# A two-layer hybrid encoder kernel: PSUM bank order of the FFN, order of VectorE's work, and one operation moved from GpSimd to VectorE

### What is the reference?

```python
D_MODEL, SEQ, DEPTH, N_HEADS, HEAD_DIM = 1024, 512, 2, 4, 64
for l in range(DEPTH):
    h = rmsnorm(x, norm_mix[l])
    proj = h @ w_in[l]
    # qa..aa: gated DeltaNet, qb kb vb: differential attention, xc gc: RG-LRU, qd..lrd: GLA
    ...
    o_a = gated_deltanet(qa, ka, va, ga, ba, aa, ...)   # conv + silu of q, k, v; chunks of 64;
                                                        # triangular solve (1 + a_kk)^-1 per chunk
    o_b = diff_attention(qb, kb, vb, ...)
    o_c = rglru_block(xc, gc, ...)
    o_d = gla(qd, kd, vd, rd, lrd, ...)                 # state update per chunk
    x = x + concatenate([o_a, o_b, o_c, o_d]) @ w_out[l]
    h = rmsnorm(x, norm_ffn[l])
    if l % 2 == 0:
        x = x + (silu(h @ w_gate) * (h @ w_up)) @ w_down      # D_FF = 2816
    else:
        x = x + moe_swiglu(h, ...)                            # top 2 of 8 experts, D_FF_EXPERT = 3584
return rmsnorm(x, norm_final)
```

### Which lines change?

`Banks.loop` takes the bank at which the loop starts, and the FFN loop starts at the bank that is next in the rotation behind the transposes of its normalisation, instead of bank 0. In `residual`, the scalings of the first three tiles for the FFN's normalisation stand ahead of the additions of the fourth tile; `norm` does only the fourth. In `project`, the GLA scan (which evicts the updates) stands ahead of the convolutions of q. In the first level of the inverse, the difference of identity and masked tile is computed by VectorE instead of GpSimd.

```diff
@@ class Banks
-    def loop(self, keys, outer=None):
+    def loop(self, keys, first):
 
         per, place = [0] * NBANK, {}
         for i, k in enumerate(keys):
-            b = i % NBANK
+            b = (first + i) % NBANK
             per[b] += 1
             place[k] = (b, per[b])
         return place, per
@@ build
-    ffn_place, ffn_per = bk.loop([(g, w) for g in range(2)
-                                  for w in ["g0", "u0", "g1", "u1"] + [f"y{i}" for i in range(8)]])
     ffn_base = None
@@
         bk.take(*[("nT", l, "f", d) for d in range(KD)])
         if l == 0:
+            ffn_first = bk.next % NBANK
+            ffn_place, ffn_per = bk.loop([(g, w) for g in range(2)
+                                          for w in ["g0", "u0", "g1", "u1"] + [f"y{i}" for i in range(8)]], ffn_first)
             ffn_base = list(bk.count)
             ffn_trips = FT // 4
             bk.count = [c + ffn_trips * n for c, n in zip(bk.count, ffn_per)]
-            bk.next = 0
+            bk.next = ffn_first
@@ GpSimd, levels of the inverse
                     nc.gpsimd.tensor_tensor(lt, AT[:, :, t * P:(t + 1) * P],
                                             lv[:, n, None, :].to_broadcast([P, H, P]), ALU.mult).then_inc(sem("mask_lt"), 1)
-                    if n == 0:
-                        pool.wait_ge(sem("mask_lt"), of_layer(l, "mask_lt", k + 1))
-                        nc.gpsimd.tensor_tensor(TT[:, t, :].rearrange("p (h w) -> p h w", h=H), idb, lt,
-                                                ALU.subtract).then_inc(sem("tt0"), 1)
@@ VectorE
+        def scaled(l, w, src, dst, i):
+            dve.wait_ge(sem("rstd"), 2 * nth_norm(l, w) + (1 if i < NT - 1 else 2))
+            v.tensor_scalar(dst[:, i, :], src[:, i, :], rst[:, i:i + 1], None, ALU.mult).then_inc(sem("xn"), 1)
+
         def norm(l, w, src, dst):
-            for i in range(NT):
-                dve.wait_ge(sem("rstd"), 2 * nth_norm(l, w) + (1 if i < NT - 1 else 2))
-                v.tensor_scalar(dst[:, i, :], src[:, i, :], rst[:, i:i + 1], None, ALU.mult).then_inc(sem("xn"), 1)
+            for i in range(NT - 1 if w == "f" else 0, NT):
+                scaled(l, w, src, dst, i)
@@ project
             conv_a(l, "k0", "k1")
             gla_scores(l)
-            conv_a(l, "q0", "q1")
             gla_scan(l)
-            conv_a(l, "v0", "v1")
+            conv_a(l, "q0", "q1", "v0", "v1")
             gdn_decay(l)
@@ gdn, levels of the inverse
                     if n == 0:
+                        dve.wait_ge(sem("mask_lt"), of_layer(l, "mask_lt", t + 1))
+                        v.tensor_tensor(TT[:, t, :].rearrange("p (h w) -> p h w", h=H),
+                                        ident[:, None, :].to_broadcast([P, H, P]),
+                                        LT[t % 2].rearrange("p (h w) -> p h w", h=H), ALU.subtract).then_inc(sem("tt0"), 1)
                         u = use(("p", l, 0, t))
@@ residual
             for i in range(NT):
+                if i == NT - 1:
+                    for t in range(NT - 1):
+                        scaled(l, "f", X, XN, t)
                 for n in range(2):
                     evacuated(dve, use(("wc", l, i, n)))
                     add_part(l, "wo", i, n)
```

### Where does the old version spend its time?

How to read it: one execution, slowest core, us unless ns; L and a number is a source line. 1 busy time by engine, 2 the same in 40 slices (tenths; PEclk the granted TensorE clock), 3 DMA queues, 4 the chain that set the end, 5 groups by cost and what they waited for, 6 DMA issues and landing times.

```text
span 2503.6 us, 37881 instructions
## 1 busy us (share of the span) xinstructions
PE 2321.7 (93%) x13936; PEld 2004.1 (80%) x13937; DVE 1563.3 (62%) x1916; ACT 1147.1 (46%) x1495; POOL 248.5 (10%) x152
## 2 busy tenths in 40 slices
PE   8999989999998999988898997999998999989894
PEld 6778646888887777744898997999898999988893
DVE  3576554444542485464786664444886768878886
ACT  3422233221213432232775553434776557777674
POOL 3544100000002444201000000000000000000001
PEclk9999999999999999999999998999999999999997
DMA  5215593222203212003896784555897778989896
GB/s 185 90 34 208 197 308 135 101 100 88 84 12 110 85 50 85 34 1 134 301 352 257 271 282 154 186 199 207 291 353 276 281 284 318 353 308 353 313 349 224
DMA packets 89928, 497.70 MB, mean 199 GB/s; under 512 B 9024, under 2 KB 9296, under 8 KB 56944
## 3 DMA queue, kind: packets, MB, share of 16 engines
q1 hardware_dynamic: 85632, 481.48, 53.5%
q0 software_dynamic: 2304, 8.39, 0.9%
q10 hardware_dynamic: 1920, 6.82, 0.8%
HBM read 480.13 MB, written 51.45 MB: 212 GB/s over the span
## 4 chain that ended last, share of the span: by engine, by line
issue 53%; PE 36%; DVE 7%; POOL 2%; ACT 2%; DMA 1%; POOLq 0%; DVEq 0%; SPq 0%; ACTq 0%
PE ps L694 7%; PE ps L695 7%; PE ps L696 7%; PE ps L1043 4%; PE ps L910 3%; PE ps L893 2%; DVE MIX L1823 1%; PE ps L1001 1%; PE ps L680 1%; DMA X<-in_x 1%; POOL M L1741 1%; DVE M L2124 0%; PE ps L868 0%; POOL X L1745 0%; PE ps L745 0%
## 5 line engine op out<-in xcount | busy, mean ns | idle before, releaser
L2183 DVE TENSOR_TENSOR GUR<-REG,GUR 128x2048 fp32r<-128x2048 f32 x246 | 560.5, 2290 | 159.2 <-ACT GUR L1595 148.1
L1595 ACT ACTIVATE GUR<-REG 128x2048 fp32r<-128x2048 f32 x224 | 428.2, 1915 | 112.0 <-PE ps L1176 77.8
L1162 PE MATMUL ps<-M,REG 128*128 128x144 f32 (+2 forms) x2688 | 377.5, 303 | 28.8 <-issue 28.8
L1162 PEld LDWEIGHTS ps<-M,REG 128*128 128x128 f32 x2688 | 374.5, 194 | 29.8 <-issue 29.8
L1194 PE MATMUL ps<-GUR,HTL 128*128 128x256 f32 x1680 | 217.0, 289 | 12.2 <-DVE GUR L2183 12.2
L1630 ACT ACTIVATE REG<-ps 128x208 f32<-128x208 f32 x224 | 77.1, 344 | 325.7 <-PE ps L1162 197.7
L1194 PEld LDWEIGHTS ps<-GUR,HTL 128*128 128x128 f32 x1680 | 211.7, 196 | 12.9 <-issue 12.9
L1211 PE MATMUL ps<-GUR,HTL 128*128 128x512 f32 x840 | 206.0, 399 | 0.0
L2183 DVE TENSOR_TENSOR DR<-REG,DR 128x2048 fp32r<-128x2048 f32 x67 | 153.5, 2291 | 56.5 <-ACT DR L1595 56.4
L1176 PE MATMUL ps<-M,REG 128*128 128x144 f32 (+2 forms) x1344 | 186.0, 299 | 0.0
L1176 PEld LDWEIGHTS ps<-M,REG 128*128 128x128 f32 x1344 | 183.7, 190 | 0.0
(11 more groups left out here) (322 smaller groups left out, 3676.0 us busy)
## 6 DMA issues: line engine op xcount, KB each, us to landing
REG<-in_moe_gu SPq DMA_DIRECT2D x225, 1024.0 KB, 4.8
REG<-in_moe_d SPq DMA_DIRECT2D x112, 1024.0 KB, 6.5
REG<-in_w_in SPq DMA_DIRECT2D x50, 512.0 KB, 3.9
REG<-in_ffn_gu SPq DMA_DIRECT2D x22, 1024.0 KB, 5.2
moe_in<-in_zeros SPq DMA_DIRECT2D x25, 832.0 KB, 23.8
moe_out<-in_zeros SPq DMA_DIRECT2D x16, 832.0 KB, 55.9
REG<-in_ffn_d SPq DMA_DIRECT2D x11, 1024.0 KB, 4.9
REG<-in_w_out SPq DMA_DIRECT2D x4, 2048.0 KB, 10.4
```

Source lines behind the costliest of these rows:

```text
L1162: ins = mm(ps[j][:, 256 * s:256 * s + width], w[:, s, k, :], xet[:, k, 0:width], start=(k == 0), stop=(k == KD - 1))
L1595: fn(dst[:, 0, :], src, ACT.Copy).then_inc(sem("w_high"), 1)
L2183: return v.tensor_tensor(dst, src, high.bitcast(F32), ALU.subtract)
```

### What were the times without the change?

| | before |
|---|---|
| median of 3 runs, us | 2503.54 |
| lowest, highest, us | 2500.86, 2504.22 |
| the profiled execution, its own time, us | 2505.46 |
| its span in the profile, us | 2503.6 |
| mean granted TensorE clock | 0.961 |
| TensorE (matmul) busy, us | 2321.7 (93%) |
| VectorE busy, us | 1563.3 (62%) |
| ScalarE busy, us | 1147.1 (46%) |
| GpSimd busy, us | 248.5 (10%) |
| 16 DMA engines, mean rate over the span, GB/s | 199 |

### What was predicted before the run?

TensorE, busy 93% of the span, bounds the kernel, so only its standstills and lower clock count. Gains of 8 + 5.5 + 5.8 + 3 = 22 us, less 2 us, gave 2483 us, between 2474 and 2493.

### What happened to the run time?

Run time went down by 0.54%.

| | before | after |
|---|---|---|
| median of 20 runs each, us | 2503.45 | 2492.23 |
| lowest, highest, us | 2497.72, 2512.58 | 2483.11, 2501.64 |
| ratio after / before, 95% interval | | 0.9946 [0.9934, 0.9958] |
| span of the profiled execution, us | 2503.6 | 2487.0 |
| TensorE, VectorE, GpSimd busy, us | 2321.7, 1563.3, 248.5 | 2319.6, 1572.0, 235.1 |

The ratio is 13.5 us of 2503.45, with an interval of 10.5 to 16.5 us; the two medians lie 11.2 us apart.

What follows compares the result with a forecast made beforehand.

Steps and rivals of the forecast that it cites:

- The four terms: Gains forecast for update evictions, identity differences, FFN banks and early scalings: 8 + 5.5 + 5.8 + 3 = 22 us.
- FFN banks in eviction order: Entry of the dense FFN: first gate matmul starts after the first HTL eviction, 3.4 us, plus 2.4 us of clock: 5.8 us.
- Three scalings ahead of the last additions: FFN normalisation: three scalings fill VectorE's idle time, transposes end some 1.5 us earlier in each layer: 3 us.
- Identity differences on VectorE: First level of the inverse: four differences leave GpSimd, shortening TensorE's mask wait by 2.5 to 3 us a layer: 5.5 us.
- Update evictions ahead of the q convolutions: Projections: TensorE's 6.8 us wait for L1960 goes, decay evictions stay where they were; about 4 us a layer, 8 us.
- port contention and waits that move: Whole kernel: 2 us taken off the 22 us for VectorE and GpSimd contending and waits only moving.
- The counter-case of the forecast: First level and decay tiles: VectorE limits, evictions delayed 5 us a layer beyond gains, clock drops in four places; 2510 us; slower 0.03.

### Why the time fell by 13 us and not by 20 us

**The measured outcome.** The kernel took 0.9946 of its time before, [0.9934, 0.9958]. The main cause is the entry of the dense FFN, where TensorE no longer waits 4.2 us for a PSUM bank and then runs at the lower clock: of the 8.4 us that the two profiles show ahead of the experts, 6.5 us lie between the output projection of layer 0 and the end of the FFN. With the FFN's banks started at bank 0 again and the rest of the change kept, nothing of the gain was left (1.0015 [0.9995, 1.0035]); the bank order alone, on the kernel before, gave 0.9964 [0.9948, 0.9979].

**How far the forecast's number was luck.** The median of 2492.23 us lies inside the forecast's 2474 to 2493 us by less than 1 us. The four terms were to give 22 us, less 2 us; where the profiles let them be measured they gave 8.3 us (5.5, 2, 2.4 and -1.6 us). The rest of the measured 13.5 us belongs to no term as far as these profiles tell, and without it the time would have been outside the range.

**FFN banks in eviction order: forecast 5.8 us, measured 5.2 to 5.5 us. Right, with its mechanism.** The forecast read the wait of 4.2 us ahead of the first gate matmul as that of a bank evicted sixth, and counted the lower clock behind it. The edits show both: in the changed kernel TensorE waited 1.0 us, the granted clock stayed at 1.00, and matmuls started 0.23 us apart from the second on. With bank 0 back, the wait was 4.2 us, the clock 0.57 over the 5 us behind it and the matmuls 0.43 us apart at its start. A granted clock of 0.5 is 1.2 GHz, and it fell while TensorE stood still: it was 0.74 over the 5 us that end with the wait, and 1.00 for the matmuls ahead of it. By the Trainium skill, TensorE: Matmul & The Clock Gate, "What's actually happening", the throttled state is the default and activity releases it. The trace agrees: the clock rose again only after some 4 us of matmuls at the lower level. A stretch in which the clock fell though TensorE was busy is told below.

**Three scalings ahead of the last additions: forecast 3 us, measured about 2 us.** With all four scalings behind the last addition again, in one profiled execution, the way from the output projection to the end of the FFN took 1.0 us more and in layer 1 the way from there to the experts' input rows 1.0 us more. The mechanism was right; the forecast set 1.5 us a layer and 1.0 us came. What was missed is the chain that stays: square, two root operations, the fourth scaling. From the end of the output projection (397.33 us before, 399.72 us after) to the first HTL eviction, which TensorE waits for, it shrank from 5.65 to 4.64 us.

**Identity differences on VectorE: forecast 5.5 us, measured 2.4 us in the two profiles, about 4 us as an average over all.** Counted from the last small products ahead of the inverse (L869), the first product of the second level came 1.5 us earlier in layer 0 and 2.7 us in layer 1, but not all of it reached the output projection. VectorE had to do two operations a tile, and its differences took 1.43 us instead of 0.68 us when GpSimd masked beside them; GpSimd in turn stood idle for 1.9 us ahead of its third mask, until VectorE's first difference was done. With the differences alone put back on GpSimd, the profile shows a loss of 0.1 and 1.4 us in the two layers, and the ratio rose from 0.9946 to 0.9959 [0.9944, 0.9974], which the intervals don't separate.

**Update evictions ahead of the q convolutions: forecast 8 us gained, measured 1.6 us lost. This is the step that failed.** (With the old order put back alone, the loss comes to 0.6 us by the profiles.) The forecast said that the wait for the updates' banks would go and that TensorE would then meet the decay evictions where they had been, since "VectorE does the same work in all". The first half held: the wait of 6.8 us for the updates went. The second did not. TensorE, set free, ran ahead and released the weight buffers of the last projection tiles about 5 us earlier. So GpSimd's splits of these weights into high and low parts, which had run partly behind the convolutions of v, fell upon them: two tensor_scalar operations took 2.61 and 2.57 us instead of 0.48 us, and the first decay eviction came at 170.25 us, where it had come at 164.66 us. TensorE waited 5.6 us for it in layer 0, and its clock, 0.58 over the 5 us from 170 us, was low again behind the wait. In layer 1 TensorE waited 0.3 us there, and the layer gained 0.8 us. The forecast had taken 2 us off in all for port contention and waits that move; in layer 0 alone the copy came 5.6 us later than before. With GpSimd's splits held back until the convolutions were done and nothing else changed, the stretched operations took 0.48 us again, the wait was gone in both layers, and the kernel took 0.9916 [0.9885, 0.9948] of its time before. That this comes to about the 20 us of the forecast is luck: the profile shows 17.0 us ahead of the experts and 5.3 us in the experts' part, and the new order has 3.9 us in it and not 8 us.

In all five profiles with the new order and free splits, exactly one of the two layers had that wait at 3.9 to 5.6 us (the other at 0.3 us): layer 0 in four of them, layer 1 in the fifth. In the old order and with the splits held, none had it. So part of the kernel's scatter is a matter of which VectorE operations a split happens to meet.

The Trainium skill describes this in SBUF — State Buffer, "Who interferes with whom": VectorE and GpSimd share one pair of ports as an exclusive lock that is held for a whole instruction, and a VectorE operation in a two-port mode, or one with two SBUF inputs beside a GpSimd operation that reads SBUF, contends for it. The trace agrees: an operation of 0.48 us took 2.61 us when it began 0.4 us behind a GpSimd operation of 2.72 us, so it grew by 2.1 us where 2.3 us of the other were still to run.

Even without that wait the new order was worth less than the forecast's 4 us a layer: with the splits held back the stretch up to the small products ahead of the inverse was 2.1 us shorter than before in layer 0 and 1.8 us in layer 1. The forecast gave the clock back there, but it fell also in the version whose only wait there was of 0.7 us: 0.57 over 12 us in layer 1 with the splits held, 0.58 before. In those 12 us TensorE was busy throughout. It began them with the decay broadcast, eight products of four rows each (L824) with no wait between them; the clock was 0.97 over the 5 us in which they began and 0.50 over the next 5. So it was at 1.2 GHz for most of the stretch with or without the old wait. What lowered it there no run isolates.

**The counter-case of the forecast** had VectorE and GpSimd delay each other and new gaps drop the clock, at 2510 us. Both happened, in one place instead of four. Between profiles of the new order, a layer with the wait took 3.3 to 7.7 us longer than one without it, which was less than the gains elsewhere.

**What stays open.** The timed ratio is worth 13.5 us (10.5 to 16.5), and the two profiles show 8.4 us ahead of the experts; a second profile of nearly the same kernel, with only the banks behind the FFN put back, shows 11.2 us. The experts' part, in which nothing was moved, took 1279.8 us before and 1272.5 us after, but also 1285.8 us with the q order put back and 1274.5 us with only the banks behind the FFN put back. Its length goes with TensorE's waits ahead of the experts' gate and up products, for which the profile names no releaser or VectorE's split of their weights: 43.5 us in the part of 1272.5 us, 46.3 us in that of 1279.8 us, 57.3 us in that of 1285.8 us. What makes these waits longer or shorter was not found; that the shifted banks behind the FFN do it was tested and did not show (0.9955 [0.9937, 0.9972] with them put back). With bank 0 back for the FFN the median rose by 17 us. Of that the profile explains 5.2 us, at the FFN; it shows 6.3 us in all ahead of the experts and 12.7 us in the experts' part. So the wait and the clock at the entry of the FFN are shown, but the whole of the timed effect of the bank order, 9 us alone (5.3 to 13.0, which holds the profile's 5.5) and 17 us when put back, is not accounted for.

### What carries over to other kernels?

When a wait of the leading engine is taken away, ask what that engine releases earlier, and which engine will then run beside the one that is next to be waited for; "the same work in all" does not mean the same end if two engines slow each other. Give a loop's buffers the order in which their last users let them go: one bank out of order cost a wait of 4.2 us and half the clock for nearly 5 us behind it. And compare stretches between the same instructions: the FFN's stretch came to 390.56 to 390.59 us in all five profiles that kept its two changes, while whole executions of one kernel scattered by up to 18.5 us.

### What did the runs show that was not expected?

- An operation of VectorE that takes 0.48 us alone took 2.6 us beside one GpSimd split of 2.7 us. Both read SBUF, and the short one ended with the long one.
- A wait of 1.0 us ahead of the FFN left the clock at 1.00; one of 4.2 us dropped it to 0.5 and it took some 4 us of matmuls to come back. It also fell at the start of a stretch in which TensorE was busy throughout, beginning with eight products of four rows each (0.57 over 12 us).
- The same experts' part, instruction for instruction, took between 1272.5 and 1285.8 us in nine profiles.
